# Layer-norm sums and a 3-tap convolution moved from TensorE to VectorE in a decoder layer on eight cores

### Which function is being tuned?

```python
p = x @ w_in     # columns: B_a | C_a | v_a | val_b | gate_b | g_a | g_b
y_a = (b_a * causal_conv3(c_a * v_a)) @ w_out_a
u = val_b * sigmoid(gate_b)
u = silu(layernorm_c(causal_conv31(u) + conv_b_bias))
y_b = u @ w_out_b
mix = (sigmoid(g_a) * y_a + sigmoid(g_b) * y_b) @ w_o
x1 = layernorm(alpha * x + mix)
x2 = layernorm(alpha * x1 + relu(x1 @ w_up)**2 @ w_down)
```

### What was edited?

The sums of each layer norm are made on VectorE: chunk values and their squares are added in float32, and the ones matrix multiplies the sum (of all eight chunks, or of pairs in mix). The 3-tap convolution becomes three VectorE operations per chunk. The gated input of the 31-tap convolution is written to a DRAM tensor and read back from there into the four shifted copies, by 4 transfers per chunk where there were 16. Its layer norm is applied beside down rather than at the start of the next pass, and its chunks are placed at fixed points of S3, S1A and up. In pass 6 two of the eight down blocks are held back; they run in pass 7 between mix and up. The output is stored from the `tt` tiles, of which there are three, and all eight PSUM banks rotate. `store_at` is changed.

```diff
--- before.py
+++ after.py
-NMAIN = 6
+NMAIN = 8
...
+        LATE = 2
         seq = [B0 + k for k in range(4)] + [A0 + k for k in range(6)]
         for i in range(NPASS):
             if i < NPASS - 1:
...
-            seq += [UP0 + k for k in range(8)] + [DN0 + k for k in range(8)]
+            else:
+                seq += [DN0 + k for k in range(8 - LATE, 8)]
+            seq += [UP0 + k for k in range(8)]
+            seq += [DN0 + k for k in range(8 - LATE if i == NPASS - 2 else 8)]
...
         def store_at(blk):
-            return 0 if (blk >= S30 and blk < A0) or (blk >= UP0 and blk % 2 == 0) else 1
+            if blk < S30 or (A0 <= blk < UP0):
+                return 0
+            return blk % 3
...
+                S.dma("sp", udsem[j], u0d[i % 2, j], u0[:, j, :], reads=[("u0", j)],
+                      writes=[("u0d", i % 2, j)])
+                if j >= 2 and j - 2 < NREP:
+                    spread(i, j - 2)
+                if each is not None:
+                    each(j)
...
+        def spread(i, j):
+            r = j % NREP
+            src = u0d[i % 2, j].rearrange("(g c) n -> c g n", c=32)
+            S.dma_batch("sp", repsem[r],
+                        [(rep[r][32 * t:32 * t + 32, :, :], src[:, :, 1 + t:1 + t + RW])
+                         for t in range(4)],
+                        reads=[("u0d", i % 2, j)], writes=[("rep", r)])
+
+        class Stats:
+            def __init__(self, k):
+                self.k = k
+                self.first = None
+
+            def take(self, n, val, valid, sqv, sqid):
+                k = self.k
+                if n == 0:
+                    self.first = (val, valid, sqv, sqid)
...
+                else:
+                    self.rs = bf16_sum((sumS[k][:], val), [("sumS", k), valid])
+                    self.rq = bf16_sum((sumQ[k][:], sqv), [("sumQ", k), sqid])
+
+            def finish(self, li):
+                bm, be = nb(), nb()
+                for r, b in ((self.rs, bm), (self.rq, be)):
+                    mm(ps[b][:, :], [(ones[:, :], sbf[r][:])], reads=[("sbf", r), "ones"],
+                       writes=[("ps", b)])
+                ln_finalize(bm, be, li)
+                rel(bm, be)
+
+        def conv(i, j, st_):
+            r = j % NREP
+            b = nb()
+
...
+            S.op("pe", fn, reads=[("rep", r), "cwrep"], writes=[("ps", b)])
+            act(u[:, j, :], ps[b][:, :], AF.Identity, reads=[("ps", b), "cst"], writes=[("u", j)],
+                bias=pv[:, 0, j:j + 1])
+            q = rt("sq", 2)
+            act(sq[q][:], ps[b][:, :], AF.Square, reads=[("ps", b), "cst"], writes=[("sq", q)],
+                bias=pv[:, 0, j:j + 1])
+            rel(b)
+            if j + NREP < 8:
+                spread(i, j + NREP)
+            st_.take(j, u[:, j, :], ("u", j), sq[q][:], ("sq", q))
...
-                    act(sgt[rb][:], ps[b][:, :], AF.Copy, reads=[("ps", b)], writes=[("sgt", rb)])
+                    rk = rt("sgt", 2)
+                    kid = ("sgt", rk)
+                    tsc("dve", sgt[rk][:], c[:, 0:T], cwa[:, j, 0:1], None, ALU.mult, None,
+                        reads=[cid, "cst"], writes=[kid])
+                    for k in range(1, KA):
+                        stt(sgt[rk][:], c[:, k:k + T], cwa[:, j, k:k + 1], sgt[rk][:], ALU.mult, ALU.add,
+                            reads=[cid, kid, "cst"], writes=[kid])
+                    tten("dve", apre[:, j, :], ps[b][:, :], sgt[rk][:], ALU.mult,
+                         reads=[("ps", b), kid], writes=[("apre", j)])
                     rel(b)
-            while s1a_pend:
-                s1a_pend.pop(0)()
-
...
+                add(mbuf[:, j, :], tA[rr[0]][:], tA[rr[1]][:],
+                    reads=[("tA", rr[0]), ("tA", rr[1])], writes=[(mid, j)])
+                each(j)
...
+                q = rt("sq", 2)
+                act(sq[q][:], rbuf[:, e_, :], AF.Square, reads=[(rid, e_)], writes=[("sq", q)])
+                if e_ % 2 == 0:
+                    prev = (e_, q)
+                else:
+                    p, pq = prev
+                    rs = bf16_sum((rbuf[:, p, :], rbuf[:, e_, :]), [(rid, p), (rid, e_)])
+                    rq = bf16_sum((sq[pq][:], sq[q][:]), [("sq", pq), ("sq", q)])
+                    pend.append((e_ // 2, rs, rq))
+            return bm, be, pend, stats_mm
+
+        def mix_finish(mx):
+            bm, be, pend, stats_mm = mx
+            while pend:
+                stats_mm()
             ln_finalize(bm, be, 0)
...
-                pend = (e_, stats_prep(e_, ("res", e_)), bm, be)
-            stats_mm(*pend)
-            ln_finalize(bm, be, 1)
-            held.difference_update((bm, be))
-            rel(bm, be)
-            bank_state["n"] = (be + 1) % NMAIN
+                q = rt("sq", 2)
+                act(sq[q][:], rbuf[:, e_, :], AF.Square, reads=[(rid, e_)], writes=[("sq", q)])
+                st_.take(e_, rbuf[:, e_, :], (rid, e_), sq[q][:], ("sq", q))
+                if each is not None:
+                    each(e_)
...
+                def f_each(j, i=i):
+                    if i == 0:
+                        if j == 0:
+                            stC.finish(0)
+                        take(lnc_tasks, 2 if j in (1, 2) else 1)
+                        if j == 7:
+                            ln_flush()
+                    else:
+                        take(ln2_tasks, 1 if j % 2 else 0)
+                stage_F(i + 1, False, f_each)
...
+            def s3_each(j, i=i, last=last):
+                if not last and j in (1, 3, 5):
+                    conv(i + 1, j // 2, stC)
+                if not last:
+                    take(ln2_tasks, 1)
+                    if j == 7:
+                        ln_flush()
+            M = (xbf[(i + 1) % 2], "mer") if last else MER
+            R = (u, "u") if last else RES
+            stage_S3(i, M, s3_each)
...
+            mx = stage_mix(i, M, R)
+            if not last:
+                ln1_tasks = [(lambda e_=e_, R=R: ln1_apply(R, e_)) for e_ in range(8)]
+                for j in range(8):
                     stage_S1A(i + 1, False, j)
+                    if j == 0:
+                        mix_finish(mx)
+                    else:
+                        take(ln1_tasks, 2 if j < 3 else 1)
+                    if j in (2, 5):
+                        conv(i + 1, 3 + j // 4, stC)
+                take(ln1_tasks, 8)
                 ln_flush()
...
+            else:
+                def late_each(e_, mx=mx, R=R):
+                    if e_ == 8 - LATE:
+                        mix_finish(mx)
+                        for k in range(8):
+                            take([lambda k=k: ln1_apply(R, k, "pool" if k % 3 == 2 else "dve")], 1)
+                        ln_flush()
+                down_part(range(8 - LATE, 8), RES, stD, late_each)
+                stD.finish(1)
+                ln2_tasks = [(lambda e_=e_: ln2_apply(NPASS - 2, RES, e_)) for e_ in range(8)]
+
+            def up_each(f, i=i, last=last):
+                if not last and f in (8, 16, 24):
+                    conv(i + 1, 4 + f // 8, stC)
+                if last and f % 4 == 3:
+                    take(ln2_tasks, 1)
+            stage_up(up_each)
+            if last:
+                ln_flush()
+                down_part(range(8), R, stD)
+                stD.finish(1)
+                for e_ in range(8):
+                    ln_flush(1)
+                    ln_fin.append(ln2_apply(i, R, e_, "pool" if e_ % 3 == 2 else "dve"))
+                ln_flush()
+            else:
+                lnc_tasks = [(lambda j=j: lnc_apply(j)) for j in range(8)]
+
+                def d_each(e_, i=i):
+                    if e_ == 0:
+                        stC.finish(0)
+                    elif i < NPASS:
+                        take(lnc_tasks, 2)
+                    if e_ == 5:
+                        ln_flush()
+                if i < NPASS - 2:
+                    down_part(range(8), RES, stD, d_each)
+                    stD.finish(1)
+                    ln2_tasks = [(lambda e_=e_, i=i: ln2_apply(i, RES, e_)) for e_ in range(8)]
+                else:
+                    down_part(range(8 - LATE), RES, stD, d_each)
```

More of the change, by code:

```diff
@@ L25 @@
 NREP = 2
+NTT = 3
 ALPHA = float(2.0 ** 0.25)
@@ L154, in build_nc @@
         u = sb("u", [128, 8, T], F32)
[L155 to L158, removed]
+        sq = [sb(f"sq{i}", [128, T], F32) for i in range(2)]
+        sumS = [sb(f"sumS{i}", [128, T], F32) for i in range(2)]
+        sumQ = [sb(f"sumQ{i}", [128, T], F32) for i in range(2)]
+        sbf = [sb(f"sbf{i}", [128, T], BF16) for i in range(4)]
         mu = [sb(f"mu{i}", [128, T], F32) for i in range(2)]
         rstd = [sb(f"rstd{i}", [128, T], F32) for i in range(2)]
-        tt = [sb(f"tt{i}", [128, T], F32) for i in range(2)]
+        tt = [sb(f"tt{i}", [128, T], F32) for i in range(NTT)]
         bx = sb("bx", [128, 8, T], BF16)
@@ L164, in build_nc @@
         h = sb("h", [128, 32, T], BF16)
```

(208 more changed lines are left out.)

44 lines of the change are left out of this document (14 added, 30 removed).

### Where does the old version spend its time?

How to read it: one execution, slowest core, us unless ns; L and a number is a source line. 1 busy time by engine, 2 the same in 40 slices (tenths; PEclk the granted TensorE clock), 3 DMA queues, 4 the chain that set the end, 5 groups by cost and what they waited for, 6 DMA issues and landing times.

```text
span 2520.8 us, 34612 instructions; the slowest of 8 cores (2496.0 to 2520.8 us)
## 1 busy us (share of the span) xinstructions
PE 2296.1 (91%) x12096; PEld 1012.5 (40%) x12096; DVE 402.9 (16%) x660; ACT 1033.0 (41%) x1698; POOL 596.1 (24%) x552
## 2 busy tenths in 40 slices
PE   5787689998989999999999999999999999987596
PEld 2333234443434434444444434444444434433242
DVE  2111120012201121012300222011300122001102
ACT  2231146243552445432562435533553435623452
POOL 0031130052300721034300622025300523006300
PEclk9998899999999999999999999999999999998798
DMA  8769999957487654447443564437544464434242
GB/s 139 139 152 237 212 198 198 200 171 222 144 209 184 210 167 136 160 146 226 159 151 142 170 200 152 152 134 219 176 140 149 163 203 145 152 117 150 87 157 91
DMA packets 112330, 419.70 MB, mean 166 GB/s; under 512 B 24224, under 2 KB 57376, under 8 KB 69664
## 3 DMA queue, kind: packets, MB, share of 16 engines
q1 hardware_dynamic: 88752, 318.84, 37.5%
q0 software_dynamic: 14192, 81.86, 18.0%
q10 hardware_dynamic: 9216, 16.78, 1.8%
HBM read 392.55 MB, written 54.53 MB: 177 GB/s over the span
## 4 chain that ended last, share of the span: by engine, by line
PE 74%; DMA 9%; SPq 8%; issue 3%; ACT 3%; POOL 2%; DVE 1%; ACTq 0%; POOLq 0%; DVEq 0%
PE ps L275 70%; SPq L107 8%; PE ps L358 4%; DMA wsl<-wblk 3%; DMA wbf<-wsl 2%; POOL tt L286 2%; DMA wsl<-wbf 2%; DVE res L299 1%; ACT bft L282 1%; DMA rep<-u 1%; DMA outt<-ident 1%; DMA xft<-xblk 1%; ACT diagA L282 0%; ACT rstd L282 0%; ACT sqt L282 0%
## 5 line engine op out<-in xcount | busy, mean ns | idle before, releaser
L275 PE MATMUL ps<-xbf,wsl 128*128 128x512 bf16 x3584 | 821.8, 383 | 53.1 <-DMA wsl<-wblk 48.0
L275 PE MATMUL ps<-bx,wsl 128*128 128x512 bf16 x2560 | 580.8, 382 | 48.8 <-ACT bx L282 45.6
L275 PE MATMUL ps<-h,wsl 128*128 128x512 bf16 x2560 | 585.9, 384 | 10.2 <-DMA wsl<-wbf 6.7
L275 PEld LDWEIGHTS ps<-xbf,wsl 128*128 128x128 bf16 x3584 | 348.3, 98 | 488.8 <-issue 88.2
L282 ACT ACTIVATE tA<-ps 128x512 f32<-128x512 f32 x448 | 264.7, 593 | 387.4 <-PE ps L275 383.9
L275 PEld LDWEIGHTS ps<-bx,wsl 128*128 128x128 bf16 x2560 | 250.6, 98 | 359.4 <-issue 65.1
L275 PEld LDWEIGHTS ps<-h,wsl 128*128 128x128 bf16 x2560 | 252.6, 99 | 323.1 <-issue 30.2
L286 POOL TENSOR_TENSOR tt<-u,mu 128x512 f32<-128x512 f32 x64 | 81.2, 1268 | 822.2 <-ACT mu L282 822.2
L282 ACT ACTIVATE sqt<-res 128x512 bf16<-128x512 f32 x128 | 80.6, 630 | 451.2 <-DVE res L299 355.7
L286 POOL TENSOR_TENSOR tt<-tt,rstd 128x512 f32<-128x512 f32 x186 | 236.4, 1271 | 60.8 <-ACT rstd L282 36.3
L286 POOL TENSOR_TENSOR tt<-res,mu 128x512 f32<-128x512 f32 x122 | 154.5, 1266 | 255.8 <-ACT mu L282 198.1
(11 more groups left out here) (47 smaller groups left out, 1011.2 us busy)
## 6 DMA issues: line engine op xcount, KB each, us to landing
wsl<-wbf SPq DMA_DIRECT2D x234, 1024.0 KB, 5.9
wsl<-wblk POOLq DMA_DIRECT2D x54, 1024.0 KB, 12.2
wbf<-wsl SPq DMA_DIRECT2D x36, 1024.0 KB, 11.0
rep<-u SPq DMA_DIRECT2D x1024, 33.8 KB, 3.3
xft<-xblk POOLq DMA_DIRECT2D x64, 256.0 KB, 5.2
yblk<-outt ACTq DMA_DIRECT2D x64, 256.0 KB, 5.6
xbf<-xblk POOLq DMA_DIRECT2D x8, 1024.0 KB, 11.5
outt<-cwb SPq DMA_DIRECT2D x1, 128.0 KB, 2.6
```

The costliest lines, as they stand in the source:

```text
L275: last = e.matmul(bank_ap, lhsT=l, rhs=r, start=(start and idx == 0), stop=(stop and idx == n - 1))
```

### How long did it take before?

| what | value |
|---|---|
| median of 3 runs | 2522.59 us (2516.96 to 2524.59) |
| profiled execution, its own time | 2522.36 us |
| span of the slowest core | 2520.8 us (cores: 2496.0 to 2520.8) |
| TensorE busy | 2296.1 us, 91% |
| VectorE busy | 402.9 us, 16% |
| ScalarE busy | 1033.0 us, 41% |
| GpSimd busy | 596.1 us, 24% |
| read from DRAM, written | 392.55 MB, 54.53 MB |

### What was predicted before the run?

The prediction took TensorE, busy 91% of the span, to bound the kernel. Its terms summed as 2522 - 110 - 30 - 35 + 10 = 2357 us; it said 2355, range 2305 to 2415.

### Did it help?

Run time went down by 6.7%.

The changed kernel takes 2356.41 us (median of four runs) against 2522.35: a ratio of 0.9332, 95% interval 0.9290 to 0.9374, so 158 to 179 us less. The forecast was 2355. Microseconds said of a ratio are its difference times 2522.

The account below looks back on a forecast made before the run.

Parts of the forecast that it names:

- The matmuls: In the 3-tap convolution and the norm statistics, 480 fewer TensorE matmuls over eight passes at 0.229 us save 110 us.
- The sums of the mix norm: At mix, sums closed behind the next projection remove some 30 of 67.7 us of waits on residual copies.
- The last pass: Convolution norm beside down and two held-back down blocks take 35 off the 45.6 us of waits for normalised input.
- The first passes: They stay bound by weight loads (54.7 us of waits); ten stores move into the start; put at nothing net.
- The DRAM route: Waits for the convolution input by way of DRAM add 10 us.
- VectorE: expected to hide most of its work: About 74 added operations a pass at 0.692 us, 410 us in all on top of 403, mostly hide.
- the way to a slower kernel: Half the added VectorE work, 205 us, exposed in projection and merge stages gives about 2560 us; chance of slower 0.05.

### Why was the prediction right, and which of its terms were not?

The kernel went from 2522 to 2356 us, a ratio of 0.9332, because TensorE paces it and the change took 480 full-width matmuls and several waits from it. The mechanisms of the forecast held. That its 2355 came within 2 us is luck: the terms were off by up to 36 us, and their errors cancelled.

**The matmuls: 110 us forecast, 74 to 80 measured.** This was the main term, and it is the main cause: with 480 empty matmuls put back into the stages they had left, the kernel rose to a ratio of 0.9624, 44% of the gain (0.0292 of 0.0668). Two things were off. The forecast took the mean of all projections, 0.229 us each, which holds stretches at the lower clock: behind a wait of 22 us in the last pass of the kernel before, eight matmuls took 3.57 us at a granted clock of 0.50, and 1.89 at 1.00. The steady stream runs at 0.2156 (32 matmuls of a down block from 1255.03 to 1261.93 us), which makes 103. The Trainium skill, page "TensorE: Matmul & The Clock Gate", section "Back-to-back issue gap", gives N/2.4 + 2.5 ns as the gap of an isolated matmul of N columns, by estimate 215.8 ns at 512, and about 131 ns for a stream of weight loads and matmuls of that width; the stream measured here, each matmul with its weight load, kept to the first figure. And the forecast charged all eight passes alike. In a steady pass the 60 matmuls cost 11.6 us on the mean of the cores. The 218 of them ahead of pass 3 cost 26 us on the mean and not 47 (3 to 47 by core), since TensorE waits there for float32 weight blocks (79 us in all on the slowest core), and work in such a wait is partly free.

**The sums of the mix norm: 30 us forecast, 41 measured.** The prediction expected the waits for the copies of the residual to go, because the sums are closed only behind the next projection. That mechanism held, and its size was put too low: in passes 0 to 6 these waits fell from 48 us to 9. With the sums closed at once they were 46 again, part of it followed by a few microseconds at the 1.2 GHz level, and the kernel took 2397 us, 41 more. What TensorE would wait for is not the same, though. Before, it was the copies by ScalarE; now it is in the main the transfer of the residual chunks, which land in 7.6 us where they took 5.2, and VectorE stood waiting for them for 44 us where it was 18. So 1 to 3 us in most of the later passes are a new cost that the deferral hides as well. Why the transfers became slower was not settled; the transfer engines were 0.56 busy in a steady pass and 0.50 before.

**The last pass: 35 us forecast, 27 measured** with the held-back blocks and the early norm undone (21 by the mean of the cores' spans). The mechanism was as said: 45.6 us of waits for the normalised input went to none, and 11.7 remained behind the two blocks, which last 14 us and cover the last norm only in part.

**The first passes: nothing net forecast, some 14 us gained** by the new storing rule; the intervals of the kernels with the new and the old rule overlap, so the gain is not certain. The trace shows the move that the prediction had in mind, on the mean of the cores 42 us of waits out of pass 0 and 26 into the start and the next two passes, which leaves 16.

**The DRAM route: 10 us lost in the forecast.** The waits for the four shifted copies did not grow, they fell from 17.6 to 10.3 us. The route was not undone alone; with the four parts above put back, 16 us of gain are left for it, the eight PSUM banks and the rest together.

**VectorE: expected to hide most of its work, and it does, as far as tried.** Its busy time rose from 403 to 825 us, twelve more than 403 + 410, and here too two errors cancelled: 540 operations came instead of 592, at a mean of 0.78 us instead of 0.692. With two of the three taps left out, 110 us less, the ratio was 0.9345, no better. So the way to a slower kernel that the prediction named, half of the added work exposed, falls for the taps; TensorE waits 9 us in all for VectorE's work in the 3-tap branch. The sums were not left out in a run; what shows of them are TensorE's waits for them, 35 us in all, where the waits for the copies were 68.

So four parts account for the gain: 74 us of matmul slots, 41 of deferred sums, 27 in the last pass and 14 from the storing rule, 155 of 168 us by their single ratios and 152 together.

### What carries over to other kernels?

Price a matmul taken off a busy TensorE at its spacing in a steady stretch, and count in full only those passes in which nothing else holds TensorE; here those bound by weight loads gave back 26 of 47 us on the mean, and anything from 3 to 47 by core. Place the sums of a norm behind the next stage's first matmuls: that was worth 41 us here, a quarter of the gain, and it also covered the residual's transfers, which had become slower. A sum that comes out right is no proof of its terms; putting each part back alone, and then all together, shows whether they add up.

### What was not expected of the hardware?

In this kernel VectorE and GpSimd slow each other when operations that read two operands from SBUF run side by side. The operation of a tap, the running sum of the squares, and the product that reads PSUM and the tap's SBUF result, in the changed kernel (ns, least, median, most, then first and last start):

```profile
L283 DVE SCALAR_TENSOR_TENSOR sgt<-cvb,cwa_s,sgt x128: 750/752/2098, 68.1 to 2014.8; 128x512 f32<-128x512 bf16 x128
...
L270 DVE TENSOR_TENSOR sumQ<-sumQ,sq x80: 678/691/1757, 107.5 to 2320.4; 128x512 f32<-128x512 f32 x80
```

```profile
L270 DVE TENSOR_TENSOR apre<-ps,sgt x64: 691/692/694, 69.8 to 2015.7; 128x512 bf16<-128x512 f32 x64
```

The long ones stand beside GpSimd's norm work, whose operations, 1.27 us alone, stretch too (start us, us, engine, group):

```profile
1440.74 3.24 DVE L283 SCALAR_TENSOR_TENSOR sgt<-cvb,cwa_s,sgt 128x512 f32<-128x512 bf16 x2
...
1441.72 1.71 POOL L270 TENSOR_TENSOR tt<-res,mu 128x512 f32<-128x512 f32 x1
...
1443.58 1.54 POOL L270 TENSOR_TENSOR tt<-tt,rstd 128x512 f32<-128x512 f32 x1
...
1447.26 1.23 DVE L288 COPY cvb<-cvh 128x2 bf16<-128x2 bf16 x1
```

Of the 128 tap operations on this core the 86 that ran beside no GpSimd operation took 750 to 754 ns each; the 42 that did took 1570 at the median. The product that reads PSUM kept to 691 to 694 ns all 64 times, 22 of them beside GpSimd. The Trainium skill, page "SBUF — State Buffer", section "Who interferes with whom", says that a VectorE instruction with two SBUF inputs contends with a GpSimd instruction that reads SBUF, and that one with at most one such input does not, outside certain modes that use both ports; for the taps, the sums and the product the trace agrees. The copies of two columns, with one SBUF input, did stretch beside GpSimd, from 0.17 us alone to as much as 1.23; whether they ran in such a mode no run here shows. None of this moved the end as far as tried: with two of the three taps left out the kernel was no faster (0.9345 against 0.9332).
